# Moving the attention value product of two layers from odd to even steps of the software pipeline

## What was changed

The value product (aO) of heads 2*pair and 2*pair + 1 was issued by TensorE at step 2*pair + 5, an odd step, and copied out by VectorE at step 2*pair + 6. It is now issued at step 2*pair + 4, an even step, and copied out at step 2*pair + 5. Both loops have one step less, and the banks are handed out in the new order. No instruction is added or removed.

```diff
@@ the order of tiles (banks) @@
-            for n in range(HQ + 4):
+            for n in range(HQ + 3):
                 if n < HQ:
                     job(f"aS{L}.{n}", 2)
                 if 2 <= n < HQ + 2:
                     job(f"aT{L}.{n - 2}", 2)
-                if n >= 5 and n % 2:
-                    job(f"aO{L}.{(n - 5) // 2}", 1)
+                if n >= 4 and n % 2 == 0:
+                    job(f"aO{L}.{(n - 4) // 2}", 1)
@@ TensorE, attention(L) @@
-                for n in range(HQ + 4):
+                for n in range(HQ + 3):
...
-                    if n >= 5 and n % 2:
-                        pair = (n - 5) // 2
+                    if n >= 4 and n % 2 == 0:
+                        pair = (n - 4) // 2
                         for v in (2 * pair, 2 * pair + 1):
                             is_moved(pe, T(f"aT{L}.{v}"))
                             is_moved(pe, T(f"aT{L}.{v}", 1))
@@ VectorE, attention(L) @@
-                for n in range(HQ + 5):
+                for n in range(HQ + 4):
                     if n < HQ:
                         shift(n)
                     if 1 <= n <= HQ:
                         norm(n - 1)
-                    if n >= 6 and n % 2 == 0:
-                        pair = (n - 6) // 2
+                    if n >= 5 and n % 2 == 1:
+                        pair = (n - 5) // 2
                         copy_tile(T(f"aO{L}.{pair}"), u[:, 0, pair], S)
```

## What the kernel has to compute

```python
# both layers, for every head; q, k are normalised (and rotated in layer 2) beforehand
s_lat = einsum('qd,kd->qk', q, k) * scale + bias      # layer 2: window mask; layer 3: na_rpb and column mask
s_ctx = einsum('qd,kd->qk', q, k_c) * scale
p = softmax_f32(concatenate([s_lat, s_ctx], -1))      # layer 2: with one sink logit per head
o = p[:, :256] @ v + p[:, 256:] @ v_c
y = o @ w_o                                           # over all heads
h = h + gt1 * y
h = h + gt2 * swiglu(modulate(h, g_ffn, sh2, sc2), w_gate_up, w_down)
```

## Baseline

| | |
|---|---|
| median of three runs (lowest, highest) | 2417.93 us (2417.2, 2420.73) |
| the profiled execution: its time, its span | 2420.73 us, 2418.8 us |
| TensorE busy, matmul | 2143.9 us, 89% of the span |
| VectorE busy | 837.0 us, 35% |
| ScalarE busy | 451.2 us, 19% |
| chain that ended last | PE 69%, DMA 19%, DVE 8%, issue 2% |

### Profiler output for the unedited kernel

How to read it: one execution, slowest core, us unless ns; L and a number is a source line. 1 busy time by engine, 2 the same in 40 slices (tenths; PEclk the granted TensorE clock), 3 DMA queues, 4 the chain that set the end, 5 groups by cost and what they waited for, 6 DMA issues and landing times.

```text
span 2418.8 us, 28450 instructions
## 1 busy us (share of the span) xinstructions
PE 2143.9 (89%) x11364; PEld 1518.6 (63%) x11364; DVE 837.0 (35%) x1916; ACT 451.2 (19%) x1140; POOL 27.1 (1%) x43
## 2 busy tenths in 40 slices
PE   5999978888996897989887888798999999799999
PEld 3767734455563664766454444485788887478888
DVE  4745454220121367441112232268133015731000
ACT  1222233110000214110001111228200011531000
POOL 0000000000000000000000000000000000200000
PEclk8999999999999999999999999899999999899999
DMA  9989599999999794079989988920277433213430
GB/s 395 410 348 397 220 421 417 421 387 412 421 411 420 306 370 179 1 324 421 421 344 421 420 362 337 407 98 34 88 308 278 164 132 139 68 50 131 147 114 18
DMA packets 94193, 675.05 MB, mean 279 GB/s; under 512 B 10848, under 2 KB 11136, under 8 KB 12528
## 3 DMA queue, kind: packets, MB, share of 16 engines
q1 hardware_dynamic: 91296, 664.84, 68.0%
q0 software_dynamic: 2048, 5.21, 0.8%
q10 hardware_dynamic: 720, 3.18, 0.3%
HBM read 672.14 MB, written 1.05 MB: 278 GB/s over the span
## 4 chain that ended last, share of the span: by engine, by line
PE 69%; DMA 19%; DVE 8%; issue 2%; ACT 1%; SPq 1%; DVEq 0%; ACTq 0%
PE bank L818 68%; DMA ring<-in_moe_w 18%; DMA ring<-in_even_w_in 1%; PE bank L1371 1%; SPq L736 1%; DVE work L2517 1%; DVE work L2018 1%; ACT work L1489 1%; DVE scratch L2018 0%; DVE tiny L2502 0%; DVE work L2530 0%; DVE work L2510 0%; DVE work L2166 0%; ACT scratch L1489 0%; DVE tiny L2172 0%
## 5 line engine op out<-in xcount | busy, mean ns | idle before, releaser
L818 PE MATMUL bank<-u,ring 128*128 128x256 f32 x2912 | 647.3, 384 | 32.5 <-ACT u L1489 11.0
L818 PEld LDWEIGHTS bank<-u,ring 128*128 128x128 f32 x2912 | 560.2, 193 | 116.6 <-issue 30.3
L818 PE MATMUL bank<-ring,work 128*32 128x512 f32 (+2 forms) x2880 | 409.7, 657 | 122.1 <-DMA ring<-in_moe_w 103.6
L818 PEld LDWEIGHTS bank<-ring,work 128*32 128x32 f32 (+2 forms) x2880 | 121.1, 122 | 365.8 <-issue 364.0
L818 PE MATMUL bank<-scratch,ring 128*128 128x256 f32 x1120 | 256.4, 384 | 5.1 <-ACT scratch L1489 5.1
L818 PEld LDWEIGHTS bank<-scratch,ring 128*128 128x128 f32 x1120 | 209.9, 191 | 62.1 <-issue 29.0
L1489 ACT ACTIVATE work<-bank 128x256 f32<-128x256 f32 (+2 forms) x144 | 69.7, 486 | 931.5 <-PE bank L818 739.3
L818 PE MATMUL bank<-work 128*128 128x128 f32 (+4 forms) x1120 | 184.3, 337 | 25.5 <-ACT work L1489 7.0
L818 PEld LDWEIGHTS bank<-work 128*128 128x128 f32 (+2 forms) x1120 | 151.7, 195 | 59.2 <-issue 26.9
L818 PE MATMUL bank<-work,ring 128*128 128x256 f32 x704 | 152.4, 379 | 2.5 <-DVE work L2553 2.5
L818 PEld LDWEIGHTS bank<-work,ring 128*128 128x128 f32 x704 | 133.6, 190 | 21.4 <-issue 3.3
(11 more groups left out here) (247 smaller groups left out, 1667.1 us busy)
## 6 DMA issues: line engine op xcount, KB each, us to landing
ring<-in_moe_w SPq DMA_DIRECT2D x360, 1024.0 KB, 15.6
ring<-in_w_ada_t SPq DMA_DIRECT2D x52, 1024.0 KB, 10.1
ring<-in_w_ada SPq DMA_DIRECT2D x44, 1024.0 KB, 13.2
ring<-in_w_gate_up SPq DMA_DIRECT2D x44, 1024.0 KB, 6.9
ring<-in_w_down SPq DMA_DIRECT2D x23, 1024.0 KB, 6.9
ring<-in_ctx_gate_up SPq DMA_DIRECT2D x22, 1024.0 KB, 17.1
ring<-in_even_w_in SPq DMA_DIRECT2D x14, 1024.0 KB, 12.5
ring<-in_odd_w_in SPq DMA_DIRECT2D x12, 1024.0 KB, 10.2
```

The source lines that it names most:

```text
L818: return pe.matmul(o, l, r, start=start, stop=stop, skip_group_check=True)
```

## On the chip

New time over old: 1.0075, so slower.

The changed kernel takes 2434.19 us, the median of five runs, against 2417.63 us before: 1.0075 times as long, 95% interval 1.0054 to 1.0095, or 16.6 us slower. The forecast was 2412.4 us. The profiled execution took 2430.03 us, less than any of the five; its span is 2428.1 us, against 2418.8 us before.

What follows compares the result with a forecast made beforehand. VectorE was taken to pace both attention blocks, with TensorE bounding what follows. Layer 3's gain of 5 to 8 us, layer 2's loss of 0.4 and a possible 1 us tail loss gave -5.5 us: 2412.4 us, range 2408.5 to 2417.

Steps and rivals of the forecast that it cites:

- 5 to 8 were forecast: Layer 3 attention: hiding five waits behind products (8.3 us), less slow products and one more copy, gains 5 to 8 us.
- the 3.62 us of an even step on VectorE: Layer 3: an even step takes 3.62 us from reduction to scale, so a fast product is wholly hidden.
- 1.5 us and not 1.1: Layer 3: a product at the lower clock on an even step leaves a wait of about 1.1 us.
- the shorter distance: Layer 3: product reads probabilities turned one step earlier; if all then ran at the lower clock, time stays at 2417.5 us.
- a price for the lower clock in layer 3 alone: Layer 3: up to three slow products keep 3.3 us of the 8.3 us estimated for five waits.
- priced at a loss of 0.4 us: Layer 2: one more product and copy before the last normalisation, 0.57 and 0.33 us, about half given back: loss 0.4 us.
- the prediction had 1 us: Tail of layer 3: may lose 1 us in the same way as layer 2, by work around the last normalisation.

## Looking back

### Why the prediction was wrong

**What it got right.** In the kernel before, the scores behind a product are late in both layers: VectorE waits 0.54 to 0.57 us for them in layer 2 and 0.69 to 2.40 us in layer 3. In layer 3 an even step is longer on VectorE by the masking of the bias, and a product there can be hidden. With ScalarE's copies put ahead of its exponentials, the changed kernel took 2411.5 us against 2420.19 us; the reductions of layer 3 waited for scores only at the first step, and its attention took 71.3 us instead of 79.3, a gain of 8.0 us where 5 to 8 were forecast. One reading under that forecast was off: the 3.62 us of an even step on VectorE hold 0.48 us of idle time, and the next two even steps take 3.25 us. The product is still hidden at the full clock, but a product at the lower clock would have left 1.5 us and not 1.1. It decided little, as in that run only the last product but one of layer 3 ran at the lower clock (1.91 us for its first half; the others 1.08).

**The step that failed.** The prediction took the transposed probabilities, now used one step sooner, as lying ready, and let the product start right behind TensorE's own transposes. It had no term for ScalarE. It named the shorter distance as a risk, but priced only the lower clock in it, not a wait. ScalarE copies a step's transposes out only behind the exponentials of that same step, and these wait for VectorE to shift the scores. In the changed kernel TensorE therefore stood idle for 1.33 us before the product in each pair of steps of layer 2, for copies whose sources had been complete for over 3 us, and for 0.9 us in layer 3. The trace before held the warning:

```profile
1659.45 0.63 PE L1371 MATMUL bank<-const,work 128*128 128x128 f32 x4 [0.16 <-DVE u L1935]
...
1662.95 1.10 PE L1371 MATMUL bank<-const,work 128*128 128x128 f32 x8
...
1663.18 0.50 ACT L1489 ACTIVATE work<-work,tiny 128x256 f32<-128x256 f32 x1
...
1663.67 1.07 ACT L1489 ACTIVATE scratch<-bank 128x512 f32<-128x512 f32 x2
```

The transposes that end with the first row, at 1660.08, are copied out only at 1663.67 to 1664.74, behind the exponentials. A product on the even step, right behind the transposes at 1662.95, would be due at about 1664 us and needs these copies. The product on odd steps read copies that were a step older and never waited. ScalarE was also the busiest engine of layer 2 there (1648 to 1693 us), with 40.78 of 45 us against 38.90 of VectorE.

The Trainium skill, page "PSUM — Partial Sum Buffer", section "Engine vs sequencer instructions", says that ScalarE's queue is strictly first in, first out; the trace agrees: in the changed kernel the copies start at 1672.32 us, just as the last exponential in front of them ends (1671.83, for 0.50 us), although their sources had been complete since 1668.8 us.

**The main cause.** The product, moved one step sooner, waits for ScalarE's copies, and with the exponentials it closed a loop: the product holds back the next scores, these VectorE's shift, this ScalarE's exponentials, these the copies, and these the next product. A pair of steps in layer 2 went from 7.5 to 10.22 us, and the attention of layer 2 from 68.3 to 86.9 us; VectorE, busy 31.59 of 50 us, no longer set the pace there. Putting ScalarE's copies first, with nothing else changed, took 2434.19 us down to 2411.5 us. The same edit on the kernel before made no difference (0.9995, interval 0.9985 to 1.0004), so the order on ScalarE matters only through the product's new place.

**The clock is half of it.** The 1.33 us came on top of 1.0 us of idle time that TensorE has in each pair while it waits for normalised probabilities, and six of the eight products of layer 2 (all but the first and the last) then ran at the 1.2 GHz level: 1.97 us for the first half instead of 1.08. With five matmuls of the identity put into the wait, the product still waited for the copies, but the granted clock was 1.00 instead of 0.83 and a pair took 8.89 us. So of the 2.7 us lost by a pair, 1.33 us is the clock and 1.4 us the wait. The prediction had a price for the lower clock in layer 3 alone and none in layer 2.

The Trainium skill, page "TensorE: Matmul & The Clock Gate", section "HAM oscillation — how this bites in real kernels", describes waits that come back in every turn of a loop and let TensorE fall to the lower clock every time, with DMA waits as its example. Here the trace shows the same pattern, with ScalarE's copies as what is waited for: clock 0.83, and 1.00 once the wait was filled. The waits are shorter than in that example, though: 1.01 and 1.33 us in each pair, against DMA waits of some 3 to 5 us.

**Layer 2 was priced at a loss of 0.4 us and lost 18.5.** Its VectorE waited 18.8 us before the six reductions behind a product (2.30, 3.28, 3.30, 3.30, 3.32, 3.32), against 2.8 us before five of them (0.54 and four times 0.57), and from the last normalisation to the last product's copy 8.1 us passed instead of 5.4. The priced term itself was too small as well: with ScalarE's copies first, and so without the loop, layer 2 still lost 1.8 us (70.15 against 68.3), 1.2 us of it between the last normalisation and the last copy (6.6 us instead of 5.4).

**Layer 3 was priced at a gain of 5 to 8 us and won 1.0.** The loop was at work there as well: six waits of 0.72 to 0.82 us stayed, and the two last products, each waiting for copies and the first of them at the lower clock, took back 3.4 us between the last normalisation and the last copy (9.0 us instead of 5.5), where the prediction had 1 us. A pair takes 8.33 us there (2110.98 to 2119.31). ScalarE has no sink's exponential in layer 3; without that exponential in layer 2, a pair took 8.53 us instead of 10.22 and the clock stayed at 1.00. With the change in layer 3 alone the kernel took 2418.33 us against 2420.19 us, an interval of 0.998 to 0.9999.

**What stays open.** Why the clock falls in layer 2 with idle times of 1.01 and 1.33 us in a pair, and not with 1.01 and 0.97 us, is not explained by these runs; they show only that it did, and what it cost. The first product of layer 2 waited 1.68 us and still ran at the full clock. Nor is it explained why the part of the program outside the two blocks, which the change does not touch, took some 8 us less in the changed kernel's profiled execution than in that of the kernel before.

### What to carry to other kernels

Before a consumer is moved closer to its producer, look at the queue of the engine in between: which work stands ahead of the copy there, and what that work waits for. An operand that was finished long ago may still sit behind an instruction that waits for the very engine that is to read it, and a chain of two queues becomes a loop. When a software pipeline is shifted on one engine, shift the neighbour's order with it: the move and ScalarE's reordering were worth +16.6 us and about 0 us alone, and -8.7 us together.

### What the runs showed of the hardware that was not expected

- In layer 2 of the changed kernel TensorE idled for 1.01, 0.16 and 1.33 us in a pair of steps, and was granted the lower clock in part of every pair from 1648 to 1698 us, at a mean of 0.83. Five matmuls of the identity put into the last of these waits (1.28 us) brought it to 1.00 and the kernel from 2434.19 to 2426.05 us, although they compute nothing.
- A 128x128 f32 matmul of the identity shows as two entries and takes about 0.235 us at the full clock (1.88 us for eight), a transposition of the same size as one entry and about 0.13 us (1.09 us for eight). Filling a wait with eight of them overshot it by some 0.4 us a pair, of the 1.33 us that the clock gave back (9.28 us a pair against 8.89 with five), and the kernel took 2432.84 us.
